# Mixer gates by tanh instead of sigmoid, two square roots in one place, and the recurrence's scans at a later place in a hybrid recurrent trunk

## What was changed

The mixer's gates are computed as tanh(x / 2), in place of sigmoid(x), which is (1 + tanh(x / 2)) / 2. The gates' bias is halved once on the chip, the 1 is added where the projection is multiplied by the gate, and the factor 1/2 goes into the residual's gate g1. In the levels of `c` ScalarE takes the recurrence's two square roots one behind the other at level 8 (before: levels 7 and 8). VectorE's last two steps of the recurrence (the product with the root and four scans, for each direction) leave levels 9 and 11 and go behind the state update of branch `c`, ahead of its new state.

```diff
--- before.py
+++ after.py
@@ -132,8 +132,8 @@
 FILL['c'][10] += ['d_g']
 
 BEGIN = {'b': {9: 'c_g'}, 'c': {5: ('gate', 2, 0), 7: ('gate', 2, 1), 9: 'd_g', 12: ('gate', 3, 0)}}
-LRU_AT = {3: 0, 4: 1, 6: 2, 7: 3, 9: 4, 11: 5}
-LRU_ACT_AT = {4: 0, 5: 1, 7: 2, 8: 3}
+LRU_AT = {3: 0, 4: 1, 6: 2, 7: 3}
+LRU_ACT_AT = {4: (0,), 5: (1,), 8: (2, 3)}
 ORDER = ['ss1', 'small']
 ORDER += [('a_k', n) for n in range(NT)] + ['a_q', ('a_v', 0)] + [('a_v', n) for n in range(1, NT)]
 ORDER += ['a_o', ('b_z', 0), ('b_z', 1), 'kch_a', 'acol', ('b_z', 2)] + [('bc', q, 0) for q in range(3)]
@@ -1096,7 +1096,7 @@
                 if n:
                     ready(act, [('proj', n - 1, i)])
                 for c in range(4):
-                    ins = A(g_sig[:, i * HO + c * OWN:i * HO + (c + 1) * OWN], bank(key)[:, c * P:c * P + OWN], ACT.Sigmoid,
+                    ins = A(g_sig[:, i * HO + c * OWN:i * HO + (c + 1) * OWN], bank(key)[:, c * P:c * P + OWN], ACT.Tanh, scale=0.5,
                             bias=V('gates', 8 * n + 4 * i + c))
                 ins.then_inc(free_sem(key), 1)
 
@@ -1207,7 +1207,8 @@
                 if i + 1 < NL and (br == 'b' or i):
                     gl_exp(m, i + 1)
                 if br == 'c' and i in LRU_ACT_AT:
-                    lru_step(LRU_ACT_AT[i])
+                    for step in LRU_ACT_AT[i]:
+                        lru_step(step)
                 for f in FILL[br][i]:
                     fill(f)
                 if i == 11:
@@ -1420,6 +1421,7 @@
             dve.wait_ge(S("cond_silu"), 1)
             dve.wait_ge(S("ld_vec"), 32)
             mod(4)
+            TSC(V('gates', 0, 32), V('gates', 0, 32), 0.5, None, ALU.mult)
             link(TSC(amul, modv[:, 8:16], 1.0, D ** 0.5, ALU.add, ALU.mult))
             TT(amul, amul, V('norm1', 0, 8), ALU.mult).then_inc(S("scale_ready"), 1)
             dve.wait_ge(*freed_at('ss1'))
@@ -1498,6 +1500,7 @@
             TT(heads(a_q), own_part(bank('a_q')), bias4('a_q'), ALU.add).then_inc(free_sem('a_q'), 1)
             ready(dve, ['a_q'])
             dve.wait_ge(S("mod_biased"), 4)
+            TSC(modv[:, 16:24], modv[:, 16:24], 0.5, None, ALU.mult)
             link(TSC(amul2, modv[:, 32:40], 1.0, None, ALU.add))
             link(TT(amul2, amul2, V('norm2', 0, 8), ALU.mult))
 
@@ -1619,12 +1622,12 @@
                     got(key)
                     if n == 0:
                         dve.wait_ge(S("lr_moved"), 1)
-                        TT(o, own_part(bank(key)), g, ALU.mult).then_inc(free_sem(key), 1)
+                        STT(out=o, in0=g, scalar=1.0, in1=own_part(bank(key)), op0=ALU.add, op1=ALU.mult).then_inc(free_sem(key), 1)
                         ready(dve, [key])
                         mark().then_inc(S("merged"), 1)
                     else:
                         dve.wait_ge(S("merged"), 2 * n + i)
-                        TT(g, own_part(bank(key)), g, ALU.mult).then_inc(S("weighted"), 1)
+                        STT(out=g, in0=g, scalar=1.0, in1=own_part(bank(key)), op0=ALU.add, op1=ALU.mult).then_inc(S("weighted"), 1)
                         dve.wait_ge(S("weighted"), 2 * n - 1 + i)
                         TT(o, o, g, ALU.add).then_inc(S("merged"), 1)
                         dve.wait_ge(S("merged"), 2 * n + i + 1)
@@ -1760,6 +1763,9 @@
                         ins = STT(out=s, in0=s, scalar=m['dec'][:, 4 * d + hh:4 * d + hh + 1],
                                   in1=bank((br, 'Sst', d))[0:dk, hh * P:(hh + 1) * P], op0=ALU.mult, op1=ALU.add)
                     ins.then_inc(free_sem((br, 'Sst', d)), 1)
+                if br == 'c':
+                    lru_step(4)
+                    lru_step(5)
                 got((br, 'Snew'))
                 ready(dve, [(br, 'Sst', 0)])
                 for hh in range(HEADS):
```

## What the kernel has to compute

```python
def token_mixers(h, lp, state):
    p = split_columns((h @ lp['w_in'] + lp['b_in']).astype(jnp.float32))
    ...
    ya = jax.nn.sigmoid(p['a_o']) * head_rms_norm(ha).reshape(bsz, t, H_A * DH_A)      # mLSTM
    ...
    yb = jax.nn.silu(p['b_g']) * head_rms_norm(hb).reshape(bsz, t, H_B * DV_B)         # HGRN2
    ...
    hc, st_c = run_bidirectional(gla_scan, (qc, kc, vc), (gc,), (Sc0,))
    yc = jax.nn.silu(p['c_g']) * head_rms_norm(hc).reshape(bsz, t, H_C * DV_C)         # GLA

    xd = depthwise_conv(p['d_x'], lp['conv_w'], lp['conv_b'])
    xdh = xd.reshape(bsz, t, H_D, DH_D)
    r = jax.nn.sigmoid(jnp.einsum('bthi,nhij->btnhj', xdh, lp['lru_w_a']) + lp['lru_b_a'])
    ig = jax.nn.sigmoid(jnp.einsum('bthi,nhij->btnhj', xdh, lp['lru_w_x']) + lp['lru_b_x'])
    log_a = -LRU_C * r * jax.nn.softplus(-lp['lru_lambda'])
    a = jnp.exp(log_a)
    u = jnp.sqrt(jnp.maximum(-jnp.expm1(2.0 * log_a), 0.0)) * (ig * xd[:, :, None, :])
    hd, st_d = run_bidirectional(lru_scan, (), (a, u), (hd0,))       # h = a * h + u, both ways
    yd = hd * jax.nn.gelu(p['d_g'])

    branches = jnp.stack([ya, yb, yc, yd], axis=0)
    proj = jnp.einsum('nbtw,nwd->nbtd', branches, lp['w_branch'])
    gates = jax.nn.sigmoid(p['gates'].reshape(bsz, t, N_BRANCH, D_MODEL))
    merged = jnp.einsum('btnd,nbtd->btd', gates, proj)
    return merged @ lp['w_out'], (*st_a, *st_b, *st_c, *st_d)

def trunk_layer(x, cond, lp, state):
    mod = (jax.nn.silu(cond) @ lp['w_mod'] + lp['b_mod'])[:, None, :]
    sh1, sc1, g1, sh2, sc2, g2 = jnp.split(mod, 6, axis=-1)
    h = rmsnorm(x, lp['norm1_g']) * (1.0 + sc1) + sh1
    mix, new_state = token_mixers(h, lp, state)
    x = x + g1 * mix
    h = rmsnorm(x, lp['norm2_g']) * (1.0 + sc2) + sh2
    return x + g2 * peer_ffn(h, ...), new_state     # 16 of 16384 experts per head and token
```

## Where the time went without the edit

| | before |
|---|---|
| time, median (lowest to highest) | 896.94 us (896.01 to 917.13) |
| the profiled execution's own time | 901.94 us |
| its span, slowest core | 900.2 us |
| spans of the eight cores | 884.4 to 900.2 us |
| busy: PE, DVE, ACT, POOL | 732.1, 445.7, 260.5, 237.6 us |
| chain that ended last, by engine | PE 51%, DMA 26%, DVE 11%, ACT 4%, issue 4%, POOL 2% |
| busy from 446 to 525 us (79.0 us): PE, DVE, ACT, POOL | 66.48, 48.88, 50.61, 33.84 us |
| the same stretch, granted clock and DMA share | 0.94, 0.45 |
| 560 to 600 us and 600 to 900 us, DMA share | 0.99, 0.93 |

### Profiler output for the unedited kernel

The page is one execution under the profiler, slowest core; times in us unless marked ns, Lnnn a source line. Parts: engine busy times, 40 slices in busy tenths (PEclk is TensorE's granted clock), DMA queues, the critical chain, the costliest instruction groups (busy, mean ns, idle before and its releaser), DMA issues.

```text
span 900.2 us, 10110 instructions; the slowest of 8 cores (884.4 to 900.2 us)
## 1 busy us (share of the span) xinstructions
PE 732.1 (81%) x3794; PEld 531.7 (59%) x3794; DVE 445.7 (50%) x948; ACT 260.5 (29%) x560; POOL 237.6 (26%) x233
## 2 busy tenths in 40 slices
PE   0469698599999999999998799889797699666664
PEld 0238687488899788874968788879341153211111
DVE  0961765742314432325918643147988744443344
ACT  1242101012631411205286512130533323232223
POOL 1351011050380131203125510003345325233220
PEclk9879899689999999989999897999999969999999
DMA  8969999313055531313242542998899999999994
GB/s 245 335 222 261 303 307 322 140 36 136 17 187 189 150 129 56 145 43 108 87 150 110 199 187 83 328 314 257 283 335 343 341 333 335 342 344 333 338 341 161
DMA packets 29473, 199.72 MB, mean 222 GB/s; under 512 B 3820, under 2 KB 4076, under 8 KB 6512
## 3 DMA queue, kind: packets, MB, share of 16 engines
q0 software_dynamic: 16816, 114.44, 38.4%
q1 hardware_dynamic: 11664, 83.56, 27.5%
q10 hardware_dynamic: 944, 1.08, 0.4%
HBM read 197.29 MB, written 1.01 MB: 220 GB/s over the span
## 4 chain that ended last, share of the span: by engine, by line
PE 51%; DMA 26%; DVE 11%; ACT 4%; issue 4%; POOL 2%; SPq 0%; DVEq 0%; POOLq 0%; ACTq 0%
PE ps L514 18%; DMA mem<-uv_in,mem 17%; PE ps L528 8%; DMA mem<-slabs_in 5%; PE ps L1010 4%; PE ps L861 3%; DVE mem L1402 2%; DMA mem<-pos_in 2%; PE ps L777 2%; DMA mem<-bf_in 2%; PE ps L825 2%; PE ps L806 1%; DVE mem L1856 1%; PE ps L570 1%; PE ps L935 1%
## 5 line engine op out<-in xcount | busy, mean ns | idle before, releaser
L1010 PE MATMUL ps<-mem 128*86 128x512 f32 x344 | 170.6, 629 | 69.5 <-ACT mem L1344 69.3
L514 PE MATMUL ps<-mem 128*128 128x256 f32 x768 | 178.3, 394 | 10.7 <-DMA mem<-slabs_in 7.1
L514 PEld LDWEIGHTS ps<-mem 128*128 128x128 f32 x768 | 150.5, 198 | 34.1 <-DMA mem<-slabs_in 7.7
L1010 PEld LDWEIGHTS ps<-mem 128*86 128x86 f32 x344 | 49.7, 160 | 186.8 <-ACT mem L1344 123.7
L1856 DVE SCALAR_TENSOR_TENSOR mem<-mem 128x1024 f32<-128x1024 f32 x86 | 105.2, 1226 | 98.8 <-DMA mem<-uv_in,mem 91.5
L2193 POOL DMA_INDIRECT mem<-uv_in,mem x86 | 93.5, 1087 | 167.4 <-DVE mem L1856 84.9
L528 PE MATMUL ps<-mem 128*128 128x128 f32 x896 | 112.9, 286 | 0.0
L528 PEld LDWEIGHTS ps<-mem 128*128 128x128 f32 x896 | 108.0, 200 | 1.7 <-issue 0.8
L1402 DVE SCALAR_TENSOR_TENSOR mem<-mem 128x1024 f32<-128x1024 f32 x48 | 59.8, 1288 | 46.8 <-DMA mem<-mods_in 46.6
L1341 ACT ACTIVATE mem<-mem 128x1 f32<-128x1 f32 x86 | 17.5, 203 | 169.4 <-DVE mem L1856 169.4
L2161 POOL TENSOR_TENSOR mem<-mem 128x192 f32<-128x192 f32 (+5 forms) x28 | 28.0, 1004 | 57.7 <-ACT mem L1183 57.7
(11 more groups left out here) (387 smaller groups left out, 943.8 us busy)
## 6 DMA issues: line engine op xcount, KB each, us to landing
mem<-slabs_in SPq DMA_DIRECT2D x68, 1024.0 KB, 8.3
mem<-mods_in POOLq DMA_DIRECT2D x16, 1024.0 KB, 14.7
mem<-bf_in SPq DMA_DIRECT2D x4, 1024.0 KB, 15.4
mem<-x_in SPq DMA_DIRECT2D x1, 2048.0 KB, 15.8
mem<-pos_in SPq DMA_DIRECT2D x1, 2048.0 KB, 21.3
mem<-uv_in,mem POOLq DMA_INDIRECT x86, 19.5
mem<-cst_in SPq DMA_DIRECT2D x1, 1323.0 KB, 22.3
mem<-lruw_in POOLq DMA_DIRECT2D x1, 1024.0 KB, 5.3
```

The lines of the kernel that those rows point to most:

```text
L514: mm = mm_(bank(key)[:, i * 256:(i + 1) * 256], hT[:, k, n * P:(n + 1) * P], slab(s + i)[:, k, :], start=(k == 0), stop=(k == KD - 1))
L1010: mm = mm_(ps[0:OWN, a, :], actz[:, i % NZ, :], v_ring[:, RING_AT[i % GR], a * 512:(a + 1) * 512], start=(i == 0), stop=(i == OWN - 1))
```

## Forecast, written ahead of the run

Up to about 554 us the third branch's ping-pong of ScalarE, GpSimd, VectorE and TensorE bounds the kernel, then slabs and gathers. Savings of 2.0 + 2.8 + about 3.5, less 0.4, make 8 us: 888.8 us, range 882.5 to 896.

## Measured

Change in run time: -1.2%.

| | before | after |
|---|---|---|
| time, median (lowest to highest) | 900.17 us (896.01 to 917.13), 11 runs | 890.37 us (886.63 to 913.06), 11 runs |
| ratio after to before, 95% interval | | 0.9884 (0.985 to 0.9919) |
| profiled execution's own time, its span | 901.94 us, 900.2 us | 892.89 us, 891.1 us |
| first to last level matmul of branch c, eight cores | 71.4 to 72.0 us | 61.7 to 61.8 us |
| last level matmul to the output's first matmul | 13.6 us | 13.6 us |

The ratio makes it 10.4 us faster (0.0116 x 900.17), between 7.3 and 13.5 by the interval. It leaves out the runs in which the cores of one half of the chip had a lower granted clock and the kernel took longer. The 896.94 us known ahead of the prediction are the median of the first three of the eleven runs before. The level stretch of branch `c` alone is 10.1 us shorter. The slowest core is core 1 in both profiles.

What follows compares the result with a forecast made beforehand.

Steps and rivals of the forecast that it cites:

- what is saved ahead of the projections arrives whole: Behind about 554 us slabs and gathers start when TensorE frees buffers, so time saved before should arrive whole.
- Table loads: ScalarE, 486 to 506 us: two of seven 1.28 us loads remain; the exponential at 506.34 comes about 2.0 us earlier.
- The load that moved in front of the recurrence's sigmoids: ScalarE: the table load at 449.80 moves in front of the sigmoids at 454.80, costing some 0.4 us.
- The pairing of the roots: ScalarE: the two loads left between 486 and 506 us are one for the root, then one for the exponential.
- GpSimd beside the multiply: GpSimd's 64x192 product takes 3.68 us beside the moved multiply and scans, 0.8 alone: 2.8 us back.
- The second scan and the d_g block: Before the last level's product: 4.0 us back, part hidden by TensorE's d_g block (6.34 us, low clock): about 3.5.
- the 4.0 us for the second direction's step: VectorE: the second scan's 1.21 + 2.80 us sits alone before the last level's product, so 4.0 us come back.
- this upper sum: A gain of up to 10 us instead of 8 if TensorE's block at 512 us runs at full clock.
- The scans in the gap ahead of the state: VectorE idles 12.67 us ahead of the state (548.60); 12.15 us of moved work fits, about 0.5 may come back.
- The danger that was named, a low clock in another block: Denser work brings the 0.5 clock of 541 to 550 us elsewhere; state, norm and projections come late: 899 us.
- The two scalings and the half-scaled gates: Two small scalings early and the half-scaled gates cost 0.3 us.

## Afterwards

### Why the prediction was right, and where its terms were off

**The outcome.** The kernel became 1.16% faster (ratio 0.9884, 0.985 to 0.9919), 10.4 us. The cause is in the third branch's fourteen levels, each a chain of an exponential on ScalarE, products on GpSimd and VectorE and a small matmul on TensorE: from the first to the last level matmul they took 71.9 us before and 61.8 us after, 10.1 us less. Of these, 2.9 us came off what stands ahead of level 10's exponential on ScalarE (table loads and GpSimd's work), 2.9 us off GpSimd's product behind it (3.68 us before, 0.80 after), 3.1 us off TensorE's block of d_g columns and the level matmul beside it, which ran at a low clock before and at the full one after, and 1.2 us off the last level, which had waited for VectorE's scans.

**Which part of the change gave it.** Moving the scans alone took 5.6 to 7.3 us off the levels. With them moved, tanh gates gave the rest, 3.1 us where the d_g block was at full clock without them too (64.6 to 61.5 us) and 4.8 us where it was not (66.3 to 61.5 us). With the scans where they were, tanh gates left 68.3 to 68.6 us on five cores of eight, beside 71.4 to 72.0 before, and 71.4 to 71.7, no clear gain, on the other three. The parts don't simply add up: the scans at their old place could swallow what ScalarE gave.

**How near the forecast came.** 888.8 us was forecast and 890.37 measured, and that flatters the sum. The forecast took 8.1 us off 896.94 us, a median of three runs; over eleven runs the kernel before took 900.17. The gain was 2.3 us larger than forecast and the start 3.2 us higher, and the two nearly cancel.

**That what is saved ahead of the projections arrives whole: not contradicted, and not shown.** The measured 10.4 us (7.3 to 13.5) stand beside 10.1 us off the levels. In the one pair of profiles the mean core began the levels 5.1 us earlier, 4.7 of them there already at the first gate and so ahead of nearly all that the change touches. It reached the third projection 15.4 us earlier, the first query block 13.0 us and its end 12.1 us earlier. From the third projection to the first query block it took 40.2 us instead of 37.8, but on different cores of the kernel before that stretch varied from 34.6 to 40.1 us. Whether a part of the gain is handed back where slabs and gathers bound the time stays open, at some 3 us.

**Table loads, 2.0 us forecast: 2.9 us measured.** The reading that tanh shares a table with the exponential was right; of seven loads between two exponentials two remained. The exponential ahead of level 10 came 2.9 us earlier counted from level 0. Most of the 0.9 us more is GpSimd's: its product and its difference two exponentials earlier took 2.39 and 1.50 us before, beside VectorE's large operations, and 0.81 and 2.39 us after, 0.7 us less. The load that moved in front of the recurrence's sigmoids, for which 0.4 us was set, cost nothing: ScalarE began the load behind them 5.15 us after level 0 in both kernels.

**The pairing of the roots: credited by the loads it removes, worth nothing.** The prediction counted two of the removed loads and did not ask which part removed them. With the roots apart again and all else changed the levels took 61.4 to 61.5 us, with four loads in place of two, 0.3 us less than with the roots joined. The first root fills a wait of ScalarE for GpSimd; joined to the second it stands in front of level 10's exponential.

**GpSimd beside the multiply, 2.8 us forecast: 2.9 us measured.** Between the exponential of level 10 and its matmul 4.4 us became 1.5. GpSimd's product took 0.80 us there instead of 3.68, and 0.79 in the kernel in which only the scans were moved.

**The second scan and the d_g block, about 3.5 us forecast: 4.3 us, but divided the other way.** The step that was wrong is the 4.0 us for the second direction's step, priced as standing alone before the last level. Put back alone, it cost 1.2 us: a gate block of TensorE, 3.84 us, runs at the same time. The kernel before shows it already. TensorE's timeline of core 1, the gate block and the last level's matmul, with the idle time before it in brackets:

```profile
519.78 3.84 PE L528 MATMUL ps<-mem 128*128 128x128 f32 x32
524.81 0.81 PE L806 MATMUL ps<-mem 64*86 64x86 f32 x8 [1.19 <-DVE mem L1721]
```

L1721 is VectorE's level product, which stands behind the second direction's scans in its queue; only 1.19 us of its lateness come out behind the block. The larger share, 3.1 us between levels 10 and 11, is the d_g block with its level's matmul, which ran at the low clock before (5.79 to 6.41 us for the block) and at full clock after (3.84 us) on all eight cores. The prediction named this as what would bring the sum from 8 to 10 us, and left its chance open. It is this upper sum that came true.

**The scans in the gap ahead of the state: they fit, but not as worked out.** 12.15 us of work was set against 12.67 us of idle. In the kernel before the gap is 12.65 to 12.67 us only on the five cores whose branch output ran partly at the low clock; on the other three it is 10.3 to 10.7 us, and there 12.15 us would not have fitted. After, it is 10.55 us on a core with the full clock, with the scans left out. What saved the step is that the work took 11.0 us, since no GpSimd product runs beside it (the first four scans 4.81 us instead of 5.87). The half microsecond over came out of the norm's wait for ScalarE.

**The danger that was named, a low clock in another block, did not show.** From the output's first matmul to the third projection the eight cores took 13.5 to 15.9 us before (mean 15.2) and 14.4 to 15.9 us after (mean 14.8). On core 1, the slowest, the output ran at full clock after (6.0 us to the state's matmul instead of 8.2), and the gate block behind the state took 5.52 us instead of 4.57; together 1.3 us less than before. Both patterns are seen on cores of one kernel, so that is not put down to the change.

**The two scalings and the half-scaled gates, 0.3 us forecast:** too small to be seen. VectorE's product of a gate and its projection took 0.50 to 0.52 us before and 0.49 to 0.51 us after, with the 1 added in it.

### What to carry to other kernels

In a ping-pong of several engines follow the chain through the engine that joins in last. A step off the path in one state of the clock is on it in the other, and what one change is worth can depend on the other: tanh gates gave 3.1 us or more on every core with the scans moved, and nothing clear on three cores of eight with the scans in place. Work put into an in-order engine costs what comes behind it in the queue less what the other engines do meanwhile; take both from the timeline before a step that "stands alone" is priced at its full duration. An idle gap is as long as the clock of the core it was read from makes it, so read it on every core. Table loads are priced by where they stand: two that fell into a wait cost no matmul anything, and removing them by joining two roots made the levels 0.3 us longer.

### What the runs showed of the hardware

**A GpSimd product stretched by a VectorE multiply that began later.** Before, the product began at 506.94 and VectorE's multiply of 128x2048 at 507.86, until 510.13; the product ended at 510.62, after 3.68 us instead of 0.8. Beside the scans that followed GpSimd's next product took 0.88 us, as it did without them, and its differences 1.41 instead of 0.61. The Trainium skill, SBUF — State Buffer, "Who interferes with whom", states that a VectorE instruction with two SBUF inputs contends with a GpSimd instruction that reads SBUF. The traces agree (3.68 against 0.79 to 0.80 us with the multiply gone). The same section says that issue order decides who blocks, and, of VectorE's two-port modes, that whoever issues first gets the shared pair for the whole instruction. If that held for this pair too, the product, 0.92 us ahead, would have ended untouched; the measurement says otherwise, with the reserve that GpSimd's recorded starts are rough.

**TensorE's clock behind a wait.** The d_g block on the eight cores of each profile, by TensorE's idle time just ahead of its level's matmul:

| idle ahead of level 10's matmul | kernels | d_g block |
|---|---|---|
| 4.7 us | before | 5.79 to 6.41 us on eight cores |
| 2.6 to 3.2 us | the two with tanh and the scans in place | 3.84 us on four cores, 5.46 to 6.40 on twelve |
| 1.8 us | scans moved, nothing else | 3.84 us on four cores, 5.47 on four |
| 0.2 to 0.3 us | after | 3.84 us on eight cores |

On core 1 of the kernel before the granted clock over the block, from 512.2 to 518.4 us, was 0.58, so most of it ran at the lower of the two levels of 1.2 and 2.4 GHz; after, from 501.9 to 505.7 us, it was 1.00. The longer the wait the more cores are slow, but after one and the same wait of 1.8 us four cores were slow and four were not, so the idle time alone doesn't decide it, and it was not tried by itself.

**A table switch cost 1.28 us and no more.** In the kernel after, the exponential at 492.72 ends at 493.25, the load begins at 493.27 and the root at 494.56. The Trainium skill, ScalarE: Activation LUTs, "What ACT_TABLE_LOAD costs", gives about 1283 ns for the load, which the trace confirms, and about 1380 ns of drain with it, of which this timeline shows nothing.
